# First feed-forward layer by Strassen's method (Winograd's form), with sums of weight quarters, and the first norm moved into the compression

**Trace summary.** The page is one execution under the profiler, slowest core; times in us unless marked ns, Lnnn a source line. Parts: engine busy times, 40 slices in busy tenths (PEclk is TensorE's granted clock), DMA queues, the critical chain, the costliest instruction groups (busy, mean ns, idle before and its releaser), DMA issues.

```text
span 1689.8 us, 28006 instructions
## 1 busy us (share of the span) xinstructions
PE 1590.7 (94%) x11347; PEld 1478.7 (88%) x11347; DVE 816.6 (48%) x1527; ACT 656.8 (39%) x1172; POOL 121.6 (7%) x155
## 2 busy tenths in 40 slices
PE   4999998999999999999987998999798999999998
PEld 3778886999999999999976776777697999999998
DVE  4777779533433335436458995222356333233331
ACT  4556665322214332233335654555414342122221
POOL 0000000000000000001052002333000000000000
PEclk9999999999999999999977999999998999999999
DMA  8324230335434354242224005999122233232331
GB/s 314 117 107 193 100 124 27 124 125 186 157 117 149 124 174 140 88 154 90 79 77 129 1 1 143 255 258 260 49 88 63 76 98 103 71 88 77 106 90 66
DMA packets 183753, 202.27 MB, mean 120 GB/s; under 512 B 9894, under 2 KB 167309, under 8 KB 181069
## 3 DMA queue, kind: packets, MB, share of 16 engines
q1 hardware_dynamic: 167637, 111.67, 21.9%
q0 software_dynamic: 11680, 89.10, 15.5%
q10 hardware_dynamic: 4352, 0.34, 0.2%
HBM read 195.86 MB, written 31.40 MB: 134 GB/s over the span
## 4 chain that ended last, share of the span: by engine, by line
PE 84%; DVE 9%; ACT 3%; issue 2%; SPq 1%; DMA 1%; POOL 0%; ACTq 0%; DVEq 0%; PEldq 0%; POOLq 0%
PE PS L852 19%; PE PS L854 19%; PE PS L853 19%; PE PS L806 3%; PE PS L808 3%; PE PS L807 3%; PE PS L790 3%; PE PS L1209 2%; PE PS L1162 1%; PE PS L1137 1%; PE PS L1185 1%; SPq L595 1%; PE PS L1190 1%; ACT DEC L1531 1%; PE PS L1227 1%
## 5 line engine op out<-in xcount | busy, mean ns | idle before, releaser
L852 PE MATMUL PS<-HNH,WHI 128*128 128x272 f32 x1408 | 408.8, 290 | 7.6 <-DVE HNL L1759 6.7
L853 PE MATMUL PS<-HNL,WHI 128*128 128x272 f32 x1408 | 406.7, 289 | 0.0
L854 PE MATMUL PS<-HNH,WLO 128*128 128x272 f32 x1408 | 406.3, 289 | 0.0
L852 PEld LDWEIGHTS PS<-HNH,WHI 128*128 128x128 f32 x1408 | 267.1, 190 | 10.3 <-issue 7.8
L1333 ACT ACTIVATE WHI<-WR 128x1024 fp32r<-128x1024 f32 (+3 forms) x144 | 164.7, 1152 | 278.4 <-DMA WR<-in_ffn_in 128.9
L1677 DVE TENSOR_TENSOR WLO<-WR,WHI 128x1024 fp32r<-128x1024 f32 (+3 forms) x144 | 192.4, 1342 | 157.3 <-ACT WHI L1333 156.6
L853 PEld LDWEIGHTS PS<-HNL,WHI 128*128 128x128 f32 x1408 | 267.8, 190 | 0.0
L854 PEld LDWEIGHTS PS<-HNH,WLO 128*128 128x128 f32 x1408 | 267.6, 190 | 0.0
L1685 DVE TENSOR_TENSOR PT<-PS,PT 64x512 fp32r<-64x512 f32 x256 | 176.4, 689 | 66.3 <-ACT PT L1340 63.3
L852 PE MATMUL PS<-HIDH,WHI 128*128 128x272 f32 x704 | 202.4, 287 | 0.0
L854 PE MATMUL PS<-HIDH,WLO 128*128 128x272 f32 x704 | 202.4, 287 | 0.0
(11 more groups left out here) (366 smaller groups left out, 2507.7 us busy)
## 6 DMA issues: line engine op xcount, KB each, us to landing
WR<-in_ffn_in SPq DMA_DIRECT2D x88, 512.0 KB, 3.7
WR<-in_ffn_out SPq DMA_DIRECT2D x32, 704.0 KB, 4.3
out_dil_s<-in_cache_dil_kv POOLq DMA_DIRECT2D x8, 2044.0 KB, 9.1
WR<-in_w_in SPq DMA_DIRECT2D x14, 648.0 KB, 4.3
BIG<-in_cache_dil_kv SPq DMA_DIRECT2D x8, 512.0 KB
WR<-in_w_out SPq DMA_DIRECT2D x8, 512.0 KB, 3.6
out_dil_s<-in_cache_dil_kv POOLq DMA_DIRECT2D x8, 508.0 KB, 5.0
out_win_s<-in_cache_win_kv POOLq DMA_DIRECT2D x8, 508.0 KB, 5.3
```

Of the source, the lines that this page charges most:

```text
L852: pe.matmul(out, a[0], b[0], start=first, stop=False)
L853: pe.matmul(out, a[0], b[1], start=False, stop=False)
L854: return pe.matmul(out, a[1], b[0], start=False, stop=last)
```

**Timings so far.**

| what | value |
|---|---|
| time, median of 3 | 1693.51 us (1692.31 to 1696.29) |
| profiled execution, its own time | 1691.56 us |
| span of the profile | 1689.8 us |
| PE busy | 1590.7 us (94%) |
| DVE busy | 816.6 us (48%) |
| ACT busy | 656.8 us (39%) |
| POOL busy | 121.6 us (7%) |
| chain that ended last | PE 84%, DVE 9%, ACT 3%, issue 2% |
| lines L852, L853 and L854 in that chain | 19% each |

**Reference program.**

```python
def swiglu(h, w_io, w_o):
    gate, up = jnp.split(h @ w_io, 2, axis=-1)
    return (jax.nn.silu(gate) * up) @ w_o
...
    for l in range(DEPTH):                       # DEPTH = 1
        x = x + 0.5 * swiglu(rms_norm(x, norm_gain[l, 0]), ffn_in[l, 0], ffn_out[l, 0])
        mix, st = token_mixer(rms_norm(x, norm_gain[l, 1]), qpos0, past_fn(l), w_in[l], ...)
        x = x + mix @ w_out[l]
        x = x + 0.5 * swiglu(rms_norm(x, norm_gain[l, 2]), ffn_in[l, 1], ffn_out[l, 1])
```

**Modification.** The weights of a chunk are taken as a 2 x 2 array: a11, a12 are the two contraction halves of gate, a21, a22 those of up; the normed tokens as b11, b12 (first contraction half, the two token halves) and b21, b22. Seven products of 4 contraction slices each take the place of eight, 84 matmuls a chunk. POOL forms the weight sums s1 = a21 + a22, s2 = s1 - a11, s4 = a12 - s2, s3 = a11 - a21; DVE forms the token differences T1 to T4 once in each feed-forward, and adds the products up from seven PSUM banks. Each of the seven weight parts (128 x 512) is split by ACT and DVE into one of seven slots, up to seven parts ahead. The hidden features go in groups of 8, 7 and 7 chunks, each followed by eight steps of the second layer; the split's rest of the hidden rows moves from DVE to POOL. All loops are written out. The squares, sum, root and reciprocal of the first norm move ahead into the last chunks of the compression. POOL still issues the copies of the caches, now between its sums. The second layer has the same matmuls as before in all.

```diff
+GROUPS = ((0, 8), (8, 7), (15, 7))
...
+            def weight_sums(f, s):                       # POOL
...
+                s1, s2, s4, s3 = (WPF[:, part_slot(q + j), 1, :] for j in (1, 2, 3, 4))
+                part_free(pool, f, q + 1)
+                nc.gpsimd.tensor_tensor(s1, a21, a22, ALU.add).then_inc(ff["weight_sums"], 1)
+                part_free(pool, f, q + 2)
+                pool.wait_ge(ff["weight_sums"], done + 1)
+                nc.gpsimd.tensor_tensor(s2, s1, a11, ALU.subtract).then_inc(ff["weight_sums"], 1)
...
+                nc.gpsimd.tensor_tensor(s4, a12, s2, ALU.subtract).then_inc(ff["weight_sums"], 1)
...
+                nc.gpsimd.tensor_tensor(s3, a11, a21, ALU.subtract).then_inc(ff["weight_sums"], 1)
+            def hid_lo(f, s):                            # POOL
+                pool.wait_ge(ff["hid_hi"], tile_no(f, s) + 1)
+                nc.gpsimd.tensor_tensor(HIDL[:, m, :], HIDF[:, m, :], HIDH[:, m, :].bitcast(F32), ALU.subtract) ...
...
+                if in_layer1:
+                    weight_sums(0, s)
+                if s and STEPS[s - 1][0]:
+                    hid_lo(0, s - 1)
...
+                def product(s, j):                       # PE
...
+                    if s and STEPS[s - 1][0]:
+                        if j:
+                            pe.wait_ge(ff["partial"], 7 * (t - 1) + (0, 5, 1, 3, 4, 6, 7)[j])
+                        else:
+                            pe.wait_ge(ff["kept"], t)
...
+                    pe.wait_ge(w_hi, Q_FFN[f] + q + 1)
+                    pe.wait_ge(w_lo, Q_FFN[f] + q + 1)
...
+                    for k in range(4):
+                        mm = three(PS[:, j, 0:HALF], part(q, k), (TH[j][:, k, :], TL[j][:, k, :]), k == 0, k == 3)
+                    mm.then_inc(w_used, 1)
...
+            def ffn(f):                                  # ACT, a chunk
+                        act.activation(SUM1, PS[:, 0, 0:HALF], ACT.Copy).then_inc(ff["kept"], 1)
+                        if after_tile:
+                            hid_hi(s - 1)
+                        for j in range(4):
+                            part_hi(f, q + j + 7)
+                        act.wait_ge(ff["partial"], 7 * t + 3)
+                        act.activation(GB[:, s % 2, 1, :], SUM3, ACT.Silu).then_inc(ff["silu"], 1)
+                        for j in (4, 5):
+                            part_hi(f, q + j + 7)
+                        act.wait_ge(ff["partial"], 7 * t + 6)
+                        act.activation(GB[:, s % 2, 0, :], SUM1, ACT.Silu).then_inc(ff["silu"], 1)
+                        part_hi(f, q + 6 + 7)
...
+            def operands(f):                             # DVE, once in each feed-forward
+                for k in range(4):
+                    scaled(k)
+                sum_of(t1, b12, b11, 4)
+                rest(0, b11)
+                for k in range(4, 8):
+                    scaled(k)
+                sum_of(t2, b22, t1, 9)
+                rest(1, t1)
+                sum_of(t4, b21, t2, 10)
+                sum_of(t3, b22, b12, 10)
...
+            def ffn(f):                                  # DVE, a chunk
+                        part_lo(f, q + 7)
+                        dve.wait_ge(ff["kept"], t + 1)
+                        add(1, SUM2, SUM1, PROD_T2, 0)
+                        add(2, SUM3, SUM2, PROD_T1, 1)
+                        add(3, SUM3, SUM3, PROD_B22, 2)
+                        part_lo(f, q + 8)
+                        add(4, SUM2, SUM2, PROD_T3, 0)
+                        add(5, SUM4, SUM2, PROD_T1, 4)
+                        for j in (2, 3, 4):
+                            part_lo(f, q + j + 7)
+                        add(6, SUM1, SUM1, PROD_B21, 0)
+                        add(7, SUM2, SUM2, PROD_T4, 0)
+                        dve.wait_ge(ff["silu"], 2 * t + 2)
+                        V.tensor_tensor(HIDF[:, x, HALF:T], GB[:, s % 2, 1, :], SUM4, ALU.mult)
+                        V.tensor_tensor(HIDF[:, x, 0:HALF], GB[:, s % 2, 0, :], SUM2, ALU.mult).then_inc(bank_free[f], 1)
+                        part_lo(f, q + 12)
+                        part_lo(f, q + 13)
```

More of the change, by code:

```diff
@@ L41, with ffn_steps @@
 KH = KD // 2
-L_BLOCK = 2 * BCH + KD
-L_IN = 2 * L_BLOCK
+GROUPS = ((0, 8), (8, 7), (15, 7))
+HB = 8
+def ffn_steps():
+    steps, q, u = [], 0, 0
+    for first, n in GROUPS:
+        for m in range(n):
+            steps.append((True, first, n, m, q, u))
+            q, u = q + 7, u + 2
+        for oc in range(KD):
+            steps.append((False, first, n, oc, q, u))
+            q, u = q + 2, u + 1
+    return steps, q, u
+STEPS, NQ, NRAW = ffn_steps()
+NSTEP = len(STEPS)
+STEP_OF = [s for s, step in enumerate(STEPS) for _ in range(7 if step[0] else 2)]
+L_IN = NQ
 L_OUT = L_IN + 2 * NCG
-L_FFN = (0, L_OUT + KD)
-L_ALL = L_FFN[1] + 2 * L_BLOCK
+Q_FFN = (0, L_OUT + KD)
+U_FFN = (0, NRAW + 2 * NCG + KD)
+PART_SLOT = (2, 3, 4, 5, 6, 0, 1)
+PROD_B11, PROD_T1, PROD_T2, PROD_B22, PROD_T3, PROD_B21, PROD_T4 = range(7)
 SLOTS = 7
@@ L262, in build @@
         rs = [{n: sem(f"rms{r}_{n}") for n in ("sq", "sum", "root", "f", "hi", "lo")} for r in range(3)]
-        ff = [{n: sem(f"ffn{f}_{n}") for n in ("silu", "free", "mul", "hi", "lo")} for f in range(2)]
+        ff = {n: sem(f"ffn_{n}") for n in ("silu", "hid_hi", "hid_lo", "kept", "partial", "weight_sums")}
+        bank_free = [sem("ffn0_banks_free"), sem("ffn1_banks_free")]
         pj_mm, pj_ev = sem("pj_mm"), sem("pj_ev")
@@ L346, in build, with part_slot, part_free, raw_landed @@
         MX1 = SM[:, 198:201]
+        def part_slot(q):
+            return PART_SLOT[q % 7]
+        def part_free(engine, f, q):
+            if q >= 7:
+                engine.wait_ge(w_used, Q_FFN[f] + q - 6)
+            elif f == 1:
+                engine.wait_ge(w_used, L_OUT + (6, 6, 7, 8, 8, 8, 8)[q])
+            elif q >= 2:
+                engine.wait_ge(m_done, NCH)
+        def raw_landed(engine, f, u):
+            engine.wait_ge(landed[u % 4], 16 * ((U_FFN[f] + u) // 4 + 1))
+        def tile_no(f, s):
+            return FCH * f + STEPS[s][1] + STEPS[s][3]
         def section_end(n):
@@ new lines, in ffn_loads @@
+            def ffn_loads(f):
+                w1 = I["ffn_in"][0, f].rearrange("(k p) n -> p k n", p=P)
+                w2 = I["ffn_out"][0, f].rearrange("(k p) n -> p k n", p=P)
+                read = [q + (7 if first else 2) for first, _, _, _, q, _ in STEPS for _ in range(2 if first else 1)]
+                for in_layer1, first, n, x, q, u0 in STEPS:
+                    for u in range(u0, u0 + (2 if in_layer1 else 1)):
+                        if u >= 4:
+                            sp.wait_ge(w_lo, Q_FFN[f] + read[u - 4])
+                        elif f:
+                            sp.wait_ge(w_used, L_OUT + (5, 6, 7, 7)[u])
+                            sp.wait_ge(w_lo, L_OUT + 5 + u)
+                        if in_layer1:
+                            c = (first + x) * P + (u - u0) * FF
+                            sp.dma_start(RAWF[:, u % 4, :].rearrange("p (k n) -> p k n", k=KD), w1[:, :, c:c + P])\
+                                .then_inc(landed[u % 4], 16)
+                        else:
+                            sp.dma_start(RAWF[:, u % 4, 0:n * P].rearrange("p (k n) -> p k n", k=n),
+                                         w2[:, first:first + n, x * P:(x + 1) * P]).then_inc(landed[u % 4], 16)
@@ L678, in _ @@
             assert len(pieces) == N_COPIES
-            for dst, src, before in pieces:
-                pool.wait_ge(w_used, 4 + 66 * before // copied)
+            def weight_sums(f, s):
+                _, _, _, _, q, u = STEPS[s]
+                done = 4 * tile_no(f, s)
+                raw_landed(pool, f, u)
+                raw_landed(pool, f, u + 1)
+                a11, a12, a21, a22 = (RAWF[:, (u + n // 2) % 4, n % 2 * 512:(n % 2 + 1) * 512] for n in range(4))
+                s1, s2, s4, s3 = (WPF[:, part_slot(q + j), 1, :] for j in (1, 2, 3, 4))
[4 more added lines that the diff above has]
+                nc.gpsimd.tensor_tensor(s2, s1, a11, ALU.subtract).then_inc(ff["weight_sums"], 1)
+                part_free(pool, f, q + 3)
+                pool.wait_ge(ff["weight_sums"], done + 2)
+                nc.gpsimd.tensor_tensor(s4, a12, s2, ALU.subtract).then_inc(ff["weight_sums"], 1)
+                part_free(pool, f, q + 4)
+                nc.gpsimd.tensor_tensor(s3, a11, a21, ALU.subtract).then_inc(ff["weight_sums"], 1)
+            def hid_lo(f, s):
+                m = STEPS[s][3]
+                pool.wait_ge(ff["hid_hi"], tile_no(f, s) + 1)
+                nc.gpsimd.tensor_tensor(HIDL[:, m, :], HIDF[:, m, :], HIDH[:, m, :].bitcast(F32), ALU.subtract)                    .then_inc(ff["hid_lo"], 1)
+            ends = [q + (7 if first else 6) for first, _, _, _, q, _ in STEPS]
+            spread = lambda before: 14 + (ends[-1] + 30 - 14) * before // copied
+            sent = 0
```

(190 more changed lines are left out.)

285 lines of the change are left out of this document (115 added, 170 removed).

**After the run.** New time over old: 1.0266, so slower.

The changed kernel takes 1739.3 us (median of 4, 1735.59 to 1741.4) against 1693.5 us before. The ratio is 1.0266, 95% interval [1.0244, 1.0287]: 46 us slower. The profiled execution took 1735.59 us, its span is 1733.5 us against 1689.8.

The account below looks back on a forecast made before the run. The prediction took the feed-forwards to be bound by TensorE alone, so removed matmuls count fully if other engines keep up. It summed 1693.5 - 65 (matmuls) + 10 (starts) + 6 (turns) + 3 (ring) = 1648 us, range 1632 to 1684.

Parts of the forecast that it names:

- The saving, 65 us: Feed-forwards: 12 matmuls fewer in each of 44 chunks, 528 x 0.124 = 65 us; a chunk shrinks from 11.9 to 10.4 us.
- POOL ... stand in a ring ... I charge 3 us: Feed-forward chunks: POOL's operations circle with DVE and ACT in about 10.4 us; the seven-part lead hides some 5; 3 us charged.
- two more turns between layers ... 6 us for all: Three chunk groups instead of two: at turns between layers the last hidden rows pass DVE, ACT and POOL; 6 us charged.
- The starts, "10 us more together": Both feed-forward starts: DVE forms operands before the first product; second and third wait some 3 and 2 us; 10 us more.
- the norm moved ahead pays for the first wait: Start of feed-forward 0: moving the first norm ahead was to make up for the wait before the first product.
- The rival named for slower: Feed-forward chunks: POOL, sharing SBUF with DVE, takes 1.9 us an operation, ring 14 us, kernel near 1740 us; slower: chance 0.09.

**Why the prediction was wrong.**

The prediction was 1648 us; the kernel takes 1739. The main cause of the outcome is that POOL and DVE block each other, which the sum left out. The change puts five operations a chunk on POOL that read SBUF, beside DVE's rests with two SBUF inputs. With POOL's operations replaced by fills, which read nothing, and everything else of the change in place, the kernel took 1668.9 us, 70 less, and DVE's rests of 512, 1.22 us on average where they meet POOL's sums, took 0.69 us where they meet its fills. 63 of the 70 us lie in the feed-forwards, nearly as much as the 528 matmuls had saved there. The fills also take POOL some 0.9 us a chunk less than its sums would alone; how much of the 70 us goes to that stays open. Two more costs came on top: the first norm moved into the compression (23 us) and the serial forming of the token operands (some 28 us more than before in both feed-forwards, where 10 were charged).

- **The saving, 65 us: right.** 528 matmul records are gone, and the pitch is still 0.125 us from matmul to matmul, so 66 us.
- **"POOL ... stand in a ring ... I charge 3 us": this is the step that failed most.** The ring is the circle in which POOL's sums of weights wait behind its rest of the hidden rows, and that for ACT and DVE, which wait for the sums before. The estimate of it priced each engine by its durations when alone: POOL 1.0 to 1.25 us an operation (its rows show 1.25 and not 1.0; alone a sum took 1.29), DVE 0.7 us a rest. Side by side they took 1.29 to 1.67 and 0.96 us on average, and a chunk 12.06 us where TensorE needs 10.57. The weight parts made up to seven ahead hid this for up to four chunks of a group, no more. The chunks behind the first ones lost 34 us in sum, where 3 were charged.
- **"two more turns between layers ... 6 us for all": mis-sized, and by the same cause.** These are the changes from a group of chunks to the second layer. There TensorE waited 13 us for POOL's rest of the hidden rows (longest wait 4.7 us), and with fills in place of POOL's operations the second layer and the hand-overs to it were 21 us shorter.
- **The starts, "10 us more together" for the serial forming of the token operands on DVE: the mechanism right, the size a third.** The waits ahead of the first product grew by 4.8 and 5.7 us. But only the second and third product were charged inside the chunk (in feed-forward 0 they waited 2.9 and 1.3 us, near the 3 and 2 us charged); in the trace nearly every product of the first chunk waits for DVE, which is busy for 23.36 of 23.5 us, and each first chunk takes 23.3 us, not 10.5. In feed-forward 0 some 7 of these 13 us are waits, and the other 6 go with the slower clock behind them (0.70 on average). That is 26 us for the two, against 8 us that the kernel before lost in the same stretch (its first blocks of eleven chunks took 136.1 and 138.0 us, its second ones 133.0). With six of seven operand rests left out the first chunk took 15.3 us and the kernel 1720.1.
- **"the norm moved ahead pays for the first wait": wrong in sign.** The compression's last matmul came 21 us later. The change also turns (transposes) x in pairs of neighbouring chunks of the compression into one PSUM bank, a line of the diff that is not among those shown above; so the second of a pair waits 2.7 us for DVE's copy, four times, and TensorE's granted clock falls to half behind each wait (0.83 on average from 56 to 66 us). The prediction did not price this. With the turns alone put back the kernel took 1722.6 us, with the whole move put back 1716.2. The wait ahead of the first product, which the move was to shorten, was 7.2 us with it and 6.3 us with it put back.
- **The rival named for slower (POOL "sharing SBUF with a busy DVE", 1740 us)** had the right cause and, by chance, the time: it priced 1.9 us an operation and a ring of 14 us in each chunk. Measured were 1.3 to 1.67 us and 12.06 us, and the rest of the 1739 came from the starts and the compression. It got 9 in 100 because no row showed both engines at work together. And it is not a ring of order: with the hidden rest one chunk later in POOL's order, the ring broken and no work added, the kernel took 1749.1 us, and DVE's rests 1.00 us on average in place of 0.90.

With the norm put back, the six operand rests left out and POOL's operations replaced by fills at once, the kernel took 1638.5 us, 56 less than before: most of the 66 us is there once these costs are out. That this lies near the 1648 predicted is in part luck, since the run leaves out six operand rests and POOL's reading, for which the prediction had charged. It is a bound and not a kernel to use.

**What to carry to other kernels.**

A duration read where an engine works alone is no price for work that is put beside another engine: before moving element-wise work from DVE to POOL, count the operations on both sides that read two SBUF tensors, and add them up as one engine's load. Here a chunk has seven rests and two products on DVE and five operations on POOL; as an estimate from their durations alone, 7 x 0.684 + 2 x 0.44 + 5 x 1.29 = 12.1 us, where TensorE needs 10.57 and the chunk took 12.06, while the prediction held 9 us of DVE and 5 to 6 us of POOL against 10.4 each by itself. The order matters beside it: with the hidden rest later the same work took 12.95 us a chunk. When a saving on TensorE needs operands formed once, price the whole chain on the engine that forms them against the first chunk, not the first product. Work moved into "free" stretches of an earlier stage must be followed through that stage's banks and queue order; here 23 us were lost to a step that was to shorten a first wait of some 6 us.

**What the runs showed of the hardware.**

- Operations of DVE and POOL that both read two SBUF inputs take turns: a 512-wide rest 0.684 us alone and 1.22 us on average beside POOL, a POOL sum 1.29 us alone and up to 2.10 us beside DVE; with one input in PSUM, or with POOL only filling, DVE keeps its time (0.43 and 0.69 us).
- POOL's two-input operation of 128x512 takes 1.29 us against DVE's 0.68, a ratio of 1.9, and its fill of the same size 0.53 us. The Trainium skill, page "GPSIMD Engine Reference", section "Performance versus the Vector engine", gives a ratio of 1.96 for an add of 2048 float32 elements a row; the trace agrees.
- Short waits cost more than themselves: behind a wait of 2.7 us in the compression TensorE's 512-column matmuls came 0.43 us apart in place of 0.235 (the granted clock at half, 1.2 GHz) for some 3 us, and in the first chunk with its chain of waits the granted clock was 0.70 on average over 23.5 us.
